# Convolution output units spread chunk by chunk over the 34 softmax jobs

### What is the reference?

```python
for l in range(DEPTH):                                   # DEPTH = 2
    q, k, v, qi, ki, wi, u, bg, ga, gb = _project(xp, w_in[l], pos_p)   # u = cg * h
    attn = _prompt_attention(q, k, v, qi, ki, wi, topk_p)  # index scores, top-k, softmax, values
    cy, cstate = _short_conv(u, zero_past, conv_w[l])      # three taps
    ...
    # the same for the sample rows, whose keys and values come from a paged cache
    ...
    branch_a = attn @ w_oa
    branch_b = (bg * cy) @ w_ob                            # the convolution's output product
    mix = (sigmoid(ga) * branch_a + sigmoid(gb) * branch_b) @ w_o
    ...                                                    # layernorm, MLP, layernorm
```

### What does the change do?

The eight chunks of each of the 8 convolution units are counted on in the same row as those of the 24 gate units, 256 chunks in all. 24 go before the first job as before, 8 after the last job, and the other 224 are spread evenly over the 34 jobs (six or seven a job instead of four or five). The first convolution unit waits chunk by chunk for its input; the convolution's evacuations move into the jobs' order on ScalarE. The list of the jobs that take two counts is worked out from the same tables as before and changes with them. `...` marks what is left out.

```diff
@@ -98,7 +98,9 @@
         + [(4, 0), (4, 4), (4, 1), (4, 2), (4, 3)] + [(c, r) for c in (5, 6, 7) for r in range(4)])
 ROWS = (P, P, P, P, GRP * 16)
 PRE = (18, 3, 3)
-SLOT_FILL = [4 if j % 17 == 1 else 5 for j in range(len(JOBS))]
+GATE_UNITS, CONV_UNITS, LAST_FILL = 24, 8, 8
+JOB_FILL = KC * (GATE_UNITS + CONV_UNITS) - sum(PRE) - LAST_FILL
+SLOT_FILL = [JOB_FILL * (j + 1) // len(JOBS) - JOB_FILL * j // len(JOBS) for j in range(len(JOBS))]
 GA_FILL = (4, 4) + (2,) * 22 + (6, 6)
 STEPS = 45
 WIDE = 4 * 544
@@ -109,9 +111,19 @@
     return 512 * (j % 2)
 
 
+def units_done(a, n):
+
+    return range(a // KC, (a + n) // KC)
+
+
 def gates_done(a, n):
 
-    return range(a // KC, (a + n) // KC)
+    return [u for u in units_done(a, n) if u < GATE_UNITS]
+
+
+def convs_done(a, n):
+
+    return [u - GATE_UNITS for u in units_done(a, n) if u >= GATE_UNITS]
 
 
 def slot_at(j):
@@ -809,20 +821,25 @@
 
 
                 jobs = l * len(JOBS)
-                gate_k = [0]
-
-                def gate_products(n):
+                fill_k = [0]
+
+                def fill(n):
 
                     for _ in range(n):
-                        u, k = gate_k[0] // KC, gate_k[0] % KC
+                        u, k = fill_k[0] // KC, fill_k[0] % KC
                         s = u % 2
                         if k == 0:
                             pe.wait_ge(lo_done[s], use(s, phase_use(s, GATES) + u // 2 + 2))
                             pe.wait_ge(evac_done[s], l * PAIR_USES + slot_use(GATES) + u // 2 + 1)
-                        mm = pair_products(PS[s], s, AXh, AXl, k)
+                        if u == GATE_UNITS:
+                            pe.wait_ge(a_ready, l * READY + 17 + k)
+                        if u < GATE_UNITS:
+                            mm = pair_products(PS[s], s, AXh, AXl, k)
+                        else:
+                            mm = pair_products(PS[s], s, AHh, AHl, k)
                         if k == KC - 1:
                             mm.then_inc(mm_done[s], 1)
-                        gate_k[0] += 1
+                        fill_k[0] += 1
 
                 def p_logits(j):
                     c, r = JOBS[j]
@@ -880,17 +897,17 @@
                     pe.matmul(PB[:, 3, 508:509], BLK[:, :], bs[:, 0:1], start=True, stop=True).then_inc(ct_mm, 1)
                     step[0] += 1
 
-                gate_products(PRE[0])
+                fill(PRE[0])
                 pe.wait_ge(tks_ready, l + 1)
                 pe.wait_ge(mp_ready, l + 1)
                 pe.wait_ge(q_ready, l + 1)
                 pe.wait_ge(qst_done, l + 1)
                 pe.wait_ge(blk_in, l * 32 + 32)
                 p_logits(0)
-                gate_products(PRE[1])
+                fill(PRE[1])
                 p_logits(1)
                 p_transposes(0)
-                gate_products(PRE[2])
+                fill(PRE[2])
                 for j in range(len(JOBS)):
                     if j + 2 < len(JOBS):
                         p_logits(j + 2)
@@ -898,22 +915,19 @@
                         p_transposes(j + 1)
                     p_values(j)
                     if j in TWO_COUNTS:
-                        gate_products(2)
+                        fill(2)
                         counts(j)
-                        gate_products(SLOT_FILL[j] - 2)
+                        fill(SLOT_FILL[j] - 2)
                         counts(j)
                     else:
-                        gate_products(3)
+                        fill(3)
                         counts(j)
-                        gate_products(SLOT_FILL[j] - 3)
-                assert gate_k[0] == 24 * KC and step[0] == STEPS
-
+                        fill(SLOT_FILL[j] - 3)
+                assert step[0] == STEPS
+                fill(LAST_FILL)
+                assert fill_k[0] == KC * (GATE_UNITS + CONV_UNITS)
                 pe.wait_ge(op_e, jobs + len(JOBS))
                 apart(pe, started)
-                with pe.Fori(0, 4) as i:
-                    for s in range(2):
-                        unit(s, l * USES[s] + i + phase_use(s, CONV), l * PAIR_USES + i + slot_use(CONV), AHh, AHl,
-                             ready=l * READY + 17 if s == 0 else None)
 
 
                 gb_k = [0]
@@ -1383,7 +1397,12 @@
                     act.copy(UE[:, 2 + RP:UE_W].rearrange("p (b t) -> p b t", t=6)[:, :, 2:6],
                              PS[s][:, 1, RP - RH:RH].rearrange("p (b t) -> p b t", t=NS)).then_inc(evac_done[s], 1)
 
-                def gate_ends(a, n):
+                def conv_evac(v):
+                    s, i = v % 2, v // 2
+                    evac(s, use(s, i + phase_use(s, CONV)), l * SLOT_USES[s] + i + slot_use(CONV),
+                         lambda: act.copy(halves(BB[:, v, :]), PS[s][:, :, 0:RH]))
+
+                def fill_ends(a, n):
                     for u in gates_done(a, n):
                         gate_high(u)
                         if u % 3 == 0:
@@ -1393,10 +1412,12 @@
                             act.wait_ge(cy_done, l * KC + c + 1)
                             apart(act, started)
                             act.copy(AHh[:, c, :], CY[:, :]).then_inc(cy_high, 1)
+                    for v in convs_done(a, n):
+                        conv_evac(v)
 
                 act.wait_ge(w_mm, l + 1)
                 apart(act, started)
-                gate_ends(0, PRE[0])
+                fill_ends(0, PRE[0])
                 act.wait_ge(ue_init, l + 1)
                 act.wait_ge(out_k[0], l * 48 + 48)
                 act.wait_ge(out_k[1], l * 48 + 48)
@@ -1447,11 +1468,11 @@
 
                 p_exp(0)
                 p_norm(0)
-                gate_ends(PRE[0], PRE[1])
+                fill_ends(PRE[0], PRE[1])
                 p_exp(1)
                 p_norm(1)
                 p_turned(0)
-                gate_ends(PRE[0] + PRE[1], PRE[2])
+                fill_ends(PRE[0] + PRE[1], PRE[2])
                 for j in range(len(JOBS)):
                     if j + 1 < len(JOBS):
                         p_turned(j + 1)
@@ -1459,14 +1480,8 @@
                     if j + 2 < len(JOBS):
                         p_exp(j + 2)
                         p_norm(j + 2)
-                    gate_ends(slot_at(j), SLOT_FILL[j])
-
-                apart(act, started)
-                with act.Fori(0, 4) as i:
-                    for s in range(2):
-                        evac(s, l * USES[s] + i + phase_use(s, CONV), l * SLOT_USES[s] + i + slot_use(CONV),
-                             lambda: act.copy(halves(BB[:, bass.ds(i * 2 + s, 1), :].rearrange("p o r -> p (o r)")),
-                                              PS[s][:, :, 0:RH]))
+                    fill_ends(slot_at(j), SLOT_FILL[j])
+                fill_ends(slot_at(len(JOBS)), LAST_FILL)
 
                 act.wait_ge(cso_t, l + 1)
                 act.wait_ge(out_small, l * 48 + 48)
@@ -2038,7 +2053,7 @@
                         threshold(step)
                         step += 1
                     late = gates(slot_at(j), SLOT_FILL[j])
-                gate_b_rest(late)
+                assert late is None
                 assert step == STEPS + 1
                 apart_drain(dve).then_inc(cso_ready, 1)
 
```

### What does the profiler show before the change?

The page is one execution under the profiler, slowest core; times in us unless marked ns, Lnnn a source line. Parts: engine busy times, 40 slices in busy tenths (PEclk is TensorE's granted clock), DMA queues, the critical chain, the costliest instruction groups (busy, mean ns, idle before and its releaser), DMA issues.

```text
span 2318.2 us, 44258 instructions
## 1 busy us (share of the span) xinstructions
PE 2207.0 (95%) x17071; PEld 2063.4 (89%) x17087; DVE 1261.9 (54%) x2163; ACT 836.3 (36%) x1503; POOL 851.7 (37%) x448
## 2 busy tenths in 40 slices
PE   7999999999999999999999999999998999999997
PEld 7989888887689999999999889889776999999996
DVE  3889566753366513223688985668235672223135
ACT  4244443334413523223343544343443153223133
POOL 4422222255534234334542222223564532433340
PEclk9999999999999999999999999999999999999998
DMA  4422121258723122232442222212685322222231
GB/s 140 146 80 79 47 55 52 59 165 277 248 85 109 56 82 82 84 89 82 121 130 67 75 71 56 55 47 73 226 289 177 99 84 64 81 88 85 83 99 48
DMA packets 331207, 239.41 MB, mean 103 GB/s; under 512 B 10648, under 2 KB 310920, under 8 KB 331064
## 3 DMA queue, kind: packets, MB, share of 16 engines
q1 hardware_dynamic: 303768, 152.85, 23.6%
q0 software_dynamic: 21248, 77.07, 9.6%
q10 hardware_dynamic: 6048, 7.48, 1.0%
HBM read 232.42 MB, written 4.96 MB: 102 GB/s over the span
## 4 chain that ended last, share of the span: by engine, by line
PE 80%; DVE 9%; issue 4%; ACT 3%; DMA 2%; POOL 1%; ACTq 0%; DVEq 0%; POOLq 0%
PE PS L605 58%; PE PS L586 10%; PE PS L966 2%; PE PB L870 1%; PE PB L980 1%; POOL KVB L517 1%; DMA KVB<-in_cache_k_dram,IDXH 1%; PE PB L843 1%; PE PB L728 1%; PE PB L1030 1%; DVE SQ L1739 1%; DVE X L1732 1%; PE PB L855 1%; DMA KVB<-in_cache_v_dram,IDXH 1%; DVE bs L1914 1%
## 5 line engine op out<-in xcount | busy, mean ns | idle before, releaser
L469 POOL TENSOR_TENSOR WL<-ST,WH 128x1024 fp32r<-128x1024 f32 x290 | 706.1, 2436 | 1293.5 <-ACT WH L1159 1293.2
L1159 ACT CAST WH<-ST 128x1024 fp32r<-128x1024 f32 x290 | 303.4, 1048 | 825.7 <-PE PS L605 677.7
L605 PE MATMUL PS<-AXh,WH 128*128 128x280 f32 x2656 | 583.7, 301 | 4.6 <-ACT GE L1487 4.6
L605 PE MATMUL PS<-AXl,WH 128*128 128x280 f32 x2656 | 560.7, 292 | 0.0
L605 PE MATMUL PS<-AXh,WL 128*128 128x280 f32 x2656 | 558.4, 292 | 0.0
L605 PEld LDWEIGHTS PS<-AXh,WH 128*128 128x128 f32 x2656 | 419.3, 189 | 15.7 <-issue 13.6
L605 PEld LDWEIGHTS PS<-AXl,WH 128*128 128x128 f32 x2656 | 424.3, 189 | 0.0
L605 PEld LDWEIGHTS PS<-AXh,WL 128*128 128x128 f32 x2656 | 421.4, 189 | 0.0
L605 PE MATMUL PS<-AHh,WH 128*128 128x280 f32 x1152 | 241.8, 291 | 3.4 <-DVE AHl L2176 3.4
L605 PE MATMUL PS<-AHl,WH 128*128 128x280 f32 x1152 | 243.2, 292 | 0.0
L605 PE MATMUL PS<-AHh,WL 128*128 128x280 f32 x1152 | 241.0, 290 | 0.0
(11 more groups left out here) (296 smaller groups left out, 3172.9 us busy)
## 6 DMA issues: line engine op xcount, KB each, us to landing
ST<-in_w_in_dram SPq DMA_DIRECT2D x114, 512.0 KB, 3.8
ST<-in_w_up_dram SPq DMA_DIRECT2D x64, 512.0 KB, 4.1
ST<-in_w_down_dram SPq DMA_DIRECT2D x64, 512.0 KB, 4.0
ST<-in_w_conv_out_dram SPq DMA_DIRECT2D x16, 512.0 KB, 4.2
ST<-in_w_attn_out_dram SPq DMA_DIRECT2D x16, 512.0 KB, 4.2
ST<-in_w_o_dram SPq DMA_DIRECT2D x16, 512.0 KB, 4.0
XIN<-in_x_prompt_dram ACTq DMA_DIRECT2D x4, 512.0 KB, 7.8
o_y_dram<-NAT ACTq DMA_DIRECT2D x3, 512.0 KB, 2.7
```

Of the source, the lines that this page charges most:

```text
L469: pool.tensor_tensor(WL[slot][:, :, :], ST[s][:, :, :], WH[slot][:, :, :].bitcast(F32), ALU.subtract).then_inc(lo_done[s], 1)
L605: mm = pe.matmul(out[:, h, 0:RH], x[:, k, :], y[:, k, RH * h:RH * h + RH], start=(k == 0 and y is hi and x is WH[slot]), stop=(k == KC - 1 ...
L1159: act.copy(WH[slot][:, :, :], ST[s][:, :, :]).then_inc(hi_done[s], 1)
```

### How fast was the old version?

| what | value |
|---|---|
| time, median of 3 runs | 2324.43 us (2322.41 to 2325.13) |
| span of the profiled execution | 2318.2 us |
| TensorE busy over the span | 2207.0 us (95%) |
| VectorE, ScalarE, GpSimd busy | 1261.9, 836.3, 851.7 us |
| softmax jobs of the first layer, 226 to 449 us | 223.0 us: TensorE busy 208.5, VectorE 141.6, ScalarE 90.9; granted clock 0.98 |
| convolution units of the first layer, 449 to 498 us | 49.0 us: TensorE busy 49.0, VectorE 38.9; granted clock 1.00 |
| first stretch of the sample attention, 506 to 560 us | 54.0 us: TensorE busy 51.0, VectorE 19.5 |

### Did it help?

The kernel now needs 1.2% less time.

| what | before | after |
|---|---|---|
| time, median | 2323.62 us (2322.41 to 2325.13) | 2296.68 us (2292.03 to 2297.45) |
| ratio | | 0.9879, 95% interval 0.9866 to 0.9892 |
| span of the profiled execution | 2318.2 us | 2294.6 us |
| TensorE busy over the span | 2207.0 us (95%) | 2200.6 us (96%) |
| chain that ended last: TensorE, VectorE, issue | 80%, 9%, 4% | 84%, 6%, 2% |

The change is faster by 26.9 us. The median before includes a fourth run that came with the result, so it is 0.8 us lower than the one given ahead.

A forecast was written before the change was run, and what follows sets the result against it. The prediction took TensorE to bound the prompt's softmax jobs, though with waits. Shorter waits for counts, probabilities and the copy give 17 us, a risen clock a little more, VectorE's tail hidden: 2306 us, range 2298 to 2317.

The forecast's parts named there:

- the three waits that would shrink: TensorE in the softmax jobs: waits for counts 12.6 us to about 2, for probabilities 3.9 to nearly 0, for the copy 6.9 to about 4.
- the distance between the two counts of a job: In jobs with two counts, filler between the counts grows by one to two chunks; waits for VectorE's counts were 2.2 us at most.
- The tail of 29.5 us of reciprocals on VectorE: Starts only around the convolution's end; expected hidden; if the sample attention's first reduction holds TensorE up, about 15 us a layer lost, 2337 us.
- the clock: TensorE's granted clock of 0.98 in the softmax jobs: a little gain on top if it rises with fewer gaps.
- the sum of the gain: Over both layers' softmax jobs: 17 us from the waits, a little on top from the clock, giving 2306 us.
- the view of the second layer: List of TensorE's waits in the second layer's softmax stretch, read as the first layer's list, a little shorter: 9.9 us.
- the waits' term: Shorter TensorE waits for counts, probabilities and the copy in both layers' softmax jobs: 17 us of gain.

### Why was the prediction right in its direction and too small?

**The main cause.** TensorE bounded the softmax jobs but stood idle between steps that depend on each other. With 6 or 7 chunks a job instead of 4 or 5 it has work there: the waits inside the jobs fell from 27.5 to 8.3 us, and with them the falls of its clock, from 8.5 to 3.4 us of lost work. That is 24.3 us in the profiled executions, whose spans differ by 23.6 us; the medians differ by 26.9 us. With the 56 chunks put back behind the last job, and the second counts with them in their old jobs, the kernel took 2322.92 us, a ratio of 1.0008 to the kernel before, and had the same 27.5 us of waits.

**What was right.** The forecast named the three waits that would shrink (counts waiting for VectorE, counts waiting for the value product's copy, transposes waiting for the probabilities) and looked for the gain in the distance between the two counts of a job. That distance matters. With the same number of chunks a job but only two between the counts the kernel took 2314.92 us, and its waits for VectorE's counts were 13.5 us, against 1.7 in the change. The tail of 29.5 us of reciprocals on VectorE was expected to be hidden, and was: in the first stretch of the sample attention, 45.4 us before and 45.0 us after, TensorE's list of waits names VectorE neither before nor after.

**The term that was mis-sized: the clock.** The step that failed is the sum of the gain. The forecast put 17 us on the waits and "a little" on the clock, 18.4 us in all (2324.43 to 2306), so about 1 us on the clock. The waits gave 19.2 us and the clock 5.1. A mean granted clock of 0.98 over 220 us looked like a detail. Looked at in 10 us pieces it is a series of five falls, each behind a wait of 2.1 to 2.5 us, and each costs 1.7 us more. This is how one of them looks on TensorE in the kernel before (start, us, operation, idle before); a pair of the filler's matmuls starts every 0.26 us ahead of the wait and every 0.47 us behind it:

```profile
382.50 0.42 PE L605 MATMUL PS<-AXh,WL 128*128 128x280 f32 x2
382.75 0.43 PE L605 MATMUL PS<-AXl,WH 128*128 128x280 f32 x2
385.30 0.38 PE L880 MATMUL PB<-bs,BLK 128*128 128x1 f32 x2 [2.12 <-DVE JK L1889]
...
387.91 0.67 PE L605 MATMUL PS<-AXh,WL 128*128 128x280 f32 x2
388.38 0.67 PE L605 MATMUL PS<-AXl,WH 128*128 128x280 f32 x2
```

So a wait of 2.12 us costs 3.8 us here. A wait behind which the clock falls costs almost double its own length here, and the forecast priced it once.

**A smaller slip: the view of the second layer began too late.** It started at 1448 us, while that layer's first logits are at 1368 us. The list showed 9.9 us of waits there; the whole of that layer's jobs has 14.0. So 4.1 us more were there to be removed than the forecast knew, and 2.3 us more stayed than it expected (8.3 against 6). That the waits' term still came out 2 us too small, and not further off, is partly luck: these two slips work against each other.

**What the forecast put no price on: which jobs take two counts.** Each job takes one count of the top-k threshold and eleven of the 34 take two. The list of the eleven is worked out from the distribution of the gate units, and so moved with it. The text ahead of the forecast says so, but the forecast's sum has no term for it. That matters: with the kernel before's list and the new chunks the kernel took 2309.90 us, with 15.8 us of waits and all of the old clock loss (8.5 us), so 11.4 us of gain were left where the change has 26.9. There VectorE was seen to spend 4.5 us on a cg unit and a softmax maximum between two linked counts; TensorE had four chunks (3.1 us) and waited 2.27 us. The trace of the kernel before shows the same pattern: 11.2 of its 12.6 us of waits for VectorE are second counts of the three two-count jobs that follow a job with a finished cg unit. In the change no two-count job follows one. With another list, of early jobs, the kernel took 2299.42 us, and its only waits for VectorE (1.87 and 1.86 us) were in the one job of that list that follows a cg unit. So the gain needs both: more chunks between linked counts, and second counts in jobs into which VectorE carries no cg unit. Four chunks didn't cover a cg unit in either run (waits of 2.27 and 1.87 us). That the change's list came out free of such jobs was luck; neither its rule nor the forecast asked for it. How much the list brings without the added chunks stays open, since no run took the new list with four or five chunks a job.

**How far the sum goes.** Waits and clock loss come from one profiled execution each, so their sum belongs beside the difference of the spans of these executions. It fits within 1 us for the change (24.3 by the sum, 23.6 by the spans), for the run with half of the convolution in the jobs (17.0 and 17.2) and for the one with early two-count jobs (17.1 and 18.0). With the kernel before's list it is 2.5 us too large (11.7 and 9.2). With only two chunks between the counts it is 5.8 us too large (9.1 and 3.3): TensorE's idle time over that whole execution fell by 4.5 us, though the waits in the jobs fell by 7.4, so some 3 us came back outside the jobs; the rest was not traced. Runs of one kernel lay up to 10 us apart (2305.66 to 2315.84 us with the kernel before's list), and beside four of the later runs the kernel before took 2321.35 us, from which the change's 2296.68 would be 24.7 us away. So of the 26.9 us some 24 are traced, and the rest lies within this spread.

### What carries over to other kernels?

Filler work pays most where it stands between two linked steps, so look for the pair whose distance the list of waits complains of, and ask what the engine at the other end does in that distance, work left over from the step before included. Price a wait of TensorE with the fall of the clock that can come behind it: look at the granted clock in pieces of some microseconds, not as a mean. When a table that moves is also the input of another choice (here, which jobs take two counts), work out what that choice becomes before forecasting.

### What did the runs show of the hardware?

Waits of 1.9 to 2.5 us were enough to bring TensorE's granted clock from 1.00 to 0.50, which are its two levels of 2.4 and 1.2 GHz (behind the waits of 2.12 us in the kernel before and of 1.87 us with early two-count jobs). But the wait's length alone doesn't decide. In the kernel before the first count of either layer waited 2.50 us, and only in the first layer the clock fell behind it. The second layer's window around that wait, at 1381 us:

```profile
1378.00:1388.00 10.00, 7.50 (x57) 6.58 (x56) 6.15 (x19) 4.97 (x13) 0.00 (x0) 1.00 0.20 54
```

With two chunks between the counts the first layer had six waits for VectorE of up to 2.1 us and no fall behind them, and with the kernel before's list of two-count jobs one fall came behind a wait of only 0.92 us. The Trainium skill (TensorE: Matmul & The Clock Gate, "Part 1: The HAM clock gate") says that the clock has these two states and follows how busy the engine has been; the trace agrees, with 1.00 and 0.50 in the windows of 1 us.

Very small VectorE operations took 2 us now and then. In the kernel before, GpSimd's subtraction and a copy of 128x2 elements (start, us, operation, idle before):

```profile
344.96 2.36 POOL L469 TENSOR_TENSOR WL<-ST,WH 128x1024 fp32r<-128x1024 f32 x1 [4.86 <-ACT WH L1159]
...
345.29 2.05 DVE L1976 COPY CSO<-UE 128x2 f32<-128x2 f32 x1
```

That copy takes 0.17 us in the median; here it ended when the subtraction did, at 347.3 us. It belongs to the cg unit ahead of one of the 2.2 us waits of the counts (352.4 us); VectorE worked with hardly a pause from 344.4 to 350.8 us, so by these rows the 1.9 us that the copy took longer went into that wait. The run with two chunks between the counts has such an operation in the chain of the counts itself:

```profile
377.77 2.37 POOL L481 TENSOR_TENSOR WL<-ST,WH 128x1024 fp32r<-128x1024 f32 x1 [5.89 <-ACT WH L1173]
377.95 2.21 DVE L1929 SCALAR_TENSOR_TENSOR bs<-bs 128x1 int32<-128x1 int32 x1
...
381.17 0.38 PE L897 MATMUL PB<-bs,BLK 128*128 128x1 f32 x2 [2.08 <-DVE JK L1904]
```

This operation takes 0.16 us in the median, so nearly all of the 2.08 us that the count waited is its 2.05 us of extra length. The change didn't take these long operations away: in the first layer's jobs operations of at most 32 elements a partition took 1.0 to 2.4 us 11 times before and 10 times after. What changed is that the chunks between the counts cover them. The Trainium skill (SBUF — State Buffer, "SBUF: two separate sides") says that VectorE and GpSimd share a pair of ports, which an operation that needs it holds for its whole length while the other engine's waits; the trace fits that, but no run here took the subtraction away.
